# Keys of all forgetting heads made in and behind the first stage, output alone in the last stage

**Trace summary.** How to read it: one execution, slowest core, us unless ns; L and a number is a source line. 1 busy time by engine, 2 the same in 40 slices (tenths; PEclk the granted TensorE clock), 3 DMA queues, 4 the chain that set the end, 5 groups by cost and what they waited for, 6 DMA issues and landing times.

```text
span 520.7 us, 6121 instructions; the slowest of 8 cores (516.0 to 520.7 us)
## 1 busy us (share of the span) xinstructions
PE 479.1 (92%) x2324; PEld 321.7 (62%) x2324; DVE 289.3 (56%) x474; ACT 161.9 (31%) x265; POOL 104.7 (20%) x53
## 2 busy tenths in 40 slices
PE   4666998999977999999999999999999999999995
PEld 1445876776765875566657667664566677646641
DVE  3899798879898151232225699856365242442112
ACT  3833424452434410030113265421112211231112
POOL 0055766767855700000000000000000000000000
PEclk9979999999999899999999999999999999999998
DMA  7999999989999777999996999979999979978891
GB/s 224 327 342 337 313 282 306 290 274 323 313 321 305 243 216 246 323 342 320 334 292 191 313 338 328 323 253 297 318 312 283 318 269 316 305 261 283 284 309 51
DMA packets 47031, 151.33 MB, mean 291 GB/s; under 512 B 5477, under 2 KB 6261, under 8 KB 46492
## 3 DMA queue, kind: packets, MB, share of 16 engines
q1 hardware_dynamic: 46780, 150.68, 89.7%
q10 hardware_dynamic: 192, 0.27, 0.1%
q0 software_dynamic: 32, 0.01, 0.0%
HBM read 150.39 MB, written 0.55 MB: 290 GB/s over the span
## 4 chain that ended last, share of the span: by engine, by line
PE 66%; DMA 14%; DVE 10%; issue 5%; ACT 3%; POOL 1%; SPq 1%; DVEq 0%; ACTq 0%
PE bank L722 12%; PE bank L587 12%; DMA w_raw<-stream 12%; PE bank L589 10%; PE bank L588 10%; DVE w_raw L1144 6%; PE bank L743 6%; PE bank L733 3%; DMA x_sb<-x 3%; DVE w_lo L1090 2%; PE bank L859 1%; PE bank L756 1%; PE bank L632 1%; PE bank L635 1%; PE bank L809 1%
## 5 line engine op out<-in xcount | busy, mean ns | idle before, releaser
L908 ACT ACTIVATE w_hi<-w_raw 128x512 fp32r<-128x512 f32 (+6 forms) x91 | 72.9, 803 | 179.4 <-DMA w_raw<-stream 160.8
L1090 DVE TENSOR_TENSOR w_lo<-w_raw,w_hi 128x512 fp32r<-128x512 f32 (+2 forms) x60 | 51.8, 869 | 78.5 <-ACT w_hi L908 78.3
L1404 POOL TENSOR_TENSOR w_lo<-w_raw,w_hi 128x896 fp32r<-128x896 f32 (+5 forms) x31 | 74.7, 2411 | 54.8 <-ACT w_hi L908 54.8
L587 PE MATMUL bank<-w_hi,h_hi 128*128 128x512 f32 (+1 forms) x192 | 72.6, 378 | 0.0
L588 PE MATMUL bank<-w_lo,h_hi 128*128 128x512 f32 (+1 forms) x192 | 68.2, 355 | 0.0
L589 PE MATMUL bank<-w_hi,h_lo 128*128 128x512 f32 (+1 forms) x192 | 68.1, 355 | 0.0
L722 PE MATMUL bank<-w_raw,xo_mix 128*64 128x512 f32 (+2 forms) x288 | 65.8, 561 | 0.0
L587 PEld LDWEIGHTS bank<-w_hi,h_hi 128*128 128x128 f32 x192 | 36.0, 188 | 24.7 <-issue 16.6
L587 PE MATMUL bank<-h_hi,w_hi 128*128 128x512 f32 x112 | 45.0, 402 | 6.4 <-POOL w_lo L1404 2.5
L632 PE MATMUL bank<-h_hi,w_hi 128*128 128x512 f32 x112 | 31.7, 426 | 14.1 <-ACT h_hi L961 14.1
L589 PE MATMUL bank<-h_hi,w_lo 128*128 128x512 f32 x112 | 43.8, 391 | 0.0
(11 more groups left out here) (199 smaller groups left out, 623.9 us busy)
## 6 DMA issues: line engine op xcount, KB each, us to landing
w_raw<-stream SPq DMA_DIRECT2D x225, 512.0 KB, 7.4
w_raw<-stream SPq DMA_DIRECT2D x34, 256.0 KB, 5.6
w_raw<-stream SPq DMA_DIRECT2D x18, 448.0 KB, 6.5
x_sb<-x SPq DMA_DIRECT2D x4, 1024.0 KB, 11.9
w_raw<-stream SPq DMA_DIRECT2D x7, 320.0 KB, 6.7
w_raw<-stream SPq DMA_DIRECT2D x8, 274.0 KB, 4.9
w_raw<-stream SPq DMA_DIRECT2D x8, 262.0 KB, 5.3
w_raw<-stream SPq DMA_DIRECT2D x2, 384.0 KB, 7.9
```

What stands on the lines that cost most here:

```text
L587: pe.matmul(dst, a_hi, b_hi, start=first, stop=False)
L908: act.activation(split(w)[0], raw(w), ACT.Copy).then_inc(hi_done, 1)
L1090: dve.tensor_tensor(lo, raw(w), hi.bitcast(F32), ALU.subtract).then_inc(lo_done, 1)
L1404: pool.tensor_tensor(lo, raw(w), hi.bitcast(F32), ALU.subtract).then_inc(pool_lo, 1)
```

**Timings so far.**

| what | before |
|---|---|
| median of 3 runs (lowest to highest) | 525.74 us (525.29 to 529.18) |
| the profiled execution's own time | 522.57 us |
| its span, slowest core (all cores) | 520.7 us (516.0 to 520.7) |
| TensorE matmul busy | 479.1 us (92%) |
| VectorE busy | 289.3 us (56%) |
| ScalarE busy | 161.9 us (31%) |
| GpSimd busy | 104.7 us (20%) |
| moved by DMA, mean rate | 151.33 MB, 291 GB/s |
| chain that ended last | TensorE 66%, DMA 14%, VectorE 10%, issue 5%, ScalarE 3% |

**Task.**

```python
mod = c_act @ w_ada[l] + b_ada[l]
shift, scale, gate = jnp.split(mod, 3, axis=-1)
h = _rms_norm(x, pre_norm[l]) * (1.0 + scale[:, None]) + shift[:, None]
proj = h @ w_in[l]
(u_a, gb_a, gc_a, z_a, q_f, k_f, v_f, f_f, z_f,
 q_n, kc_n, vc_n, ks_n, vs_n, kw_n, vw_n, g_n, z_n) = _split_columns(proj)
y_a = _short_conv(u_a, gb_a, gc_a, conv_w[l])
y_f = _forgetting_attention(...)      # per head: softmax(q k^T * scale + cum_q - cum_k, causal) v
y_n = _native_sparse_attention(...)   # gated sum of compressed, selected and window attention
y = jnp.concatenate([y_a * jax.nn.silu(z_a), y_f * jax.nn.silu(z_f),
                     y_n * jax.nn.silu(z_n)], axis=-1) @ w_out[l]
x = x + gate[:, None] * _rms_norm(y, post_norm[l])
```

**Modification.** The keys of all 6 forgetting heads are now `early` tiles. The number of `early` pieces rises from 15 to 19, and the contraction tiles in them from 80 to 112: 89 (before 60) in the first stage and 23 (before 20) in its tail. The kind `tile` is gone. Six `ada` units of the gate stand in the tail of the first stage, and all the others are in front of the last stage, which has output units only. The panels of the forgetting queries come ahead of those of the convolution's second gate and `z_a`, and the output takes the sparse-attention tiles first.

The two heads of a score used to be two full-width matmuls with queries padded with zeros (`qf_apart`, `qn_apart`); now each writes its own 64 partitions of the bank. The product with `cum_T`, a float32 matmul, becomes two float32r ones, of the rounded value and of the rest. A panel of own rows holds two partial sums on partition halves; a matmul with a stacked identity turned and added them, now a transpose turns them and VectorE adds the halves, an instruction more.

```diff
-QN_LAST, GATE_PANEL, U_PANEL, GC_PANEL, GB_PANEL, ZA_PANEL = 2, 3, 4, 5, 7, 8
+QN_LAST, GATE_PANEL, U_PANEL, GC_PANEL, QF_LAST, GB_PANEL, ZA_PANEL = 2, 3, 4, 5, 8, 9, 10
...
-KF_EARLY = 4
+KF_EARLY = HF
 EARLY_TILES = [("kw", 1)] + [("kf", i) for i in range(KF_EARLY)]
-EARLY = [(3, 0, 0, 4), (4, 1, 0, 5), (5, 2, 0, 6), (6, 3, 0, 7), (7, 4, 0, 8),
-         (8, 0, 4, 9), (9, 1, 5, 10), (10, 2, 6, 11), (11, 3, 7, 12), (12, 4, 8, 13),
-         (15, 2, 11, 16), (KT, 0, 9, 16), (KT, 1, 10, 16), (KT, 3, 12, 16), (KT, 4, 13, 16)]
+EARLY = [(3, 0, 0, 4), (4, 1, 0, 5), (5, 2, 0, 6), (6, 3, 0, 7), (7, 4, 0, 8), (8, 5, 0, 8), (9, 6, 0, 8),
+         (10, 0, 4, 11), (11, 1, 5, 12), (12, 2, 6, 13), (13, 3, 7, 14), (14, 4, 8, 15), (15, 5, 8, 16),
+         (KT, 6, 8, 16), (KT, 0, 11, 16), (KT, 1, 12, 16), (KT, 2, 13, 16), (KT, 3, 14, 16), (KT, 4, 15, 16)]
+TAIL_BANKS = (6, 5, 4, 7, 6, 5)
...
-GATES_TAIL, GATES_A, GATES_B = 0, 4, 26
-GATES_OVER = 0.8
-
-OUT_ORDER = [*range(CT), *range(CT + HF, KT), *range(CT, CT + HF)]
+GATES_TAIL, GATES_A = 6, 10
+PANELS_OVER, GATES_OVER = 0.9, 0.9
+
+OUT_ORDER = [*range(CT + HF, KT), *range(CT), *range(CT, CT + HF)]
...
     units += spread_own(weave(panel(1) + panel(2), [u for j in range(QN_LAST + 1, NOP) for u in own(j)],
-                              gate(GATES_A, GATES_B), last_over=GATES_OVER))
-    units += weave([("out", (i, half), HALF) for i in range(OUT_SPLIT) for half in range(2)],
-                   [u for i in range(KF_EARLY, HF) for u in tile("kf", i)], gate(GATES_B, 2 * KT),
-                   over=[1.0, KF_OVER, GATES_END])
+                              gate(GATES_A, 2 * KT), over=[PANELS_OVER, 1.0, GATES_OVER]))
+    units += [("out", (i, half), HALF) for i in range(OUT_SPLIT) for half in range(2)]
     units += [("out", (i, half), HALF) for half in range(2) for i in range(OUT_SPLIT, KT)]
...
-                        mm = pe.matmul(TURNED[:, t * OWN:(t + 1) * OWN], src, stack[:, 0:OWN], start=True, stop=True)
+                        mm = pe.transpose(TURNED[:, t * P:(t + 1) * P], src, ident)
...
-                        pe.matmul(SCORE[:, :], qf_apart[:, h, :], keys_f(h), start=(half == 0), stop=False)
-                    mm = pe.matmul(SCORE[:, :], head_rows[:, p, :], cum_T[:, :], start=False, stop=True)
+                        pe.matmul(SCORE[half * OWN:(half + 1) * OWN, :], qf[:, h, :], keys_f(h), start=True, stop=False)
+                    pe.matmul(SCORE[:, :], head_rows[:, p, :], cum_T[:, 0, :], start=False, stop=False)
+                    mm = pe.matmul(SCORE[:, :], head_rows[:, p, :], cum_T[:, 1, :], start=False, stop=True)
...
-                        pe.matmul(SCORE[:, 0:n], qn_apart[:, 0, :], keys[0], start=True, stop=False)
-                        mm = pe.matmul(SCORE[:, 0:n], qn_apart[:, 1, :], keys[1], start=False, stop=True)
+                        for half in range(2):
+                            mm = pe.matmul(SCORE[half * OWN:(half + 1) * OWN, 0:n], qn[:, 2 * p + half, :], keys[half],
+                                           start=True, stop=True)
...
+                    qs = [(t, kind, i) for t, (kind, i) in enumerate(OWN_PANELS[j][2]) if kind != "z"]
+                    if qs:
+                        t, kind, i = qs[0]
+                        dst = (qn if kind == "qn" else qf)[:, i:i + len(qs), :]
+                        first_half, second_half = halves(t, len(qs))
+                        fence(dve.tensor_scalar(dst, first_half, SCALE, None, ALU.mult))
+                        ins = dve.scalar_tensor_tensor(out=dst, in0=second_half, scalar=SCALE, in1=dst,
+                                                       op0=ALU.mult, op1=ALU.add)
```

More of the change, by code:

```diff
@@ L91 @@
     (Z_N + 256, 512, [("z", CT + HF + i) for i in range(2, 6)]),
+    (Q_F, 512, [("qf", i) for i in range(4)]),
+    (Q_F + 512, 256, [("qf", 4), ("qf", 5)]),
     (GB_A, 512, [("gb", i) for i in range(CT)]),
     (Z_A, 512, [("z", i) for i in range(CT)]),
-    (Q_F, 512, [("qf", i) for i in range(4)]),
-    (Q_F + 512, 256, [("qf", 4), ("qf", 5)]),
 ]
-QN_LAST, GATE_PANEL, U_PANEL, GC_PANEL, GB_PANEL, ZA_PANEL = 2, 3, 4, 5, 7, 8
+QN_LAST, GATE_PANEL, U_PANEL, GC_PANEL, QF_LAST, GB_PANEL, ZA_PANEL = 2, 3, 4, 5, 8, 9, 10
 NOP = len(OWN_PANELS)
@@ L171, in load_order @@
     units += weave(gate(0, GATES_TAIL), early(KT))
-    def tile(name, i):
-        return [("tile", (name, i, k, 8), 8 * P) for k in (0, 8)]
     def panel(b):
@@ L237 @@
 CMP_AT = [last_of("cmp", lambda a, q=q: a[0] == q) for q in range(16)]
-KF_END = {i: last_of("tile", lambda a, i=i: a[1] == i) for i in range(KF_EARLY, HF)}
 POOL_W = list(range(N_FIRST))
 def is_split(kind, where):
-    return kind in ("first", "early", "tile", "panel") or kind == "own" and where[0] in (U_PANEL, GC_PANEL)
+    return kind in ("first", "early", "panel") or kind == "own" and where[0] in (U_PANEL, GC_PANEL)
 SPLIT_W = [w for w, u in enumerate(WEIGHTS) if is_split(*LOADS[u][:2])]
@@ L257 @@
 HALF_END = last_of("out", lambda a: a[1] == 0)
-CAUSAL_AFTER = WEIGHTS[OWN_END[-1]] + NRAW
+CAUSAL_AFTER = WEIGHTS[OWN_END[GC_PANEL]] + NRAW
 GATE_LAST = max(ADA)
 GATE_AT = min(w for w, u in enumerate(WEIGHTS) if u > GATE_LAST)
-H_END = max(w for w, u in enumerate(WEIGHTS) if LOADS[u][0] in ("panel", "tile"))
+H_END = max(w for w, u in enumerate(WEIGHTS) if LOADS[u][0] == "panel")
 JOBS = [(kind, p) for p in range(PAIRS) for kind in ("sel", "win", "cmp")] + [("fox", p) for p in range(PAIRS)]
@@ L297, in plan_tasks @@
         at(OWN_END[GC_PANEL] + TURN_LAG + TAKE + 1 + tap, "conv_tap", tap)
-    at(max(PANEL_END[2], OWN_END[-1]) + 1, "logf")
-    at(max(PANEL_END[2], OWN_END[-1]) + 6, "cum")
+    at(PANEL_END[2] + 1, "logf")
+    at(PANEL_END[2] + 6, "cum")
     at(OWN_END[ZA_PANEL] + TURN_LAG + TAKE + 4, "conv_y")
@@ L303, in plan_tasks @@
     for j, (kind, p) in enumerate(JOBS):
[L304 to L311, removed]
+        w = start + JOB_STEP * j
+        if kind == "fox":
+            w = max(w, max(PANEL_END[2], OWN_END[QF_LAST]) + 7 + JOB_STEP * p)
         at(w, "score", j)
@@ L389, in layer_program @@
         (xo_mix, own3), o_late = row([("xo_mix", [P, KT, HALO], F32), ("own3", [P, KT, HALO, 2], F32R)], o)
[L390 to L393, removed]
+        (cum_T, head_rows, causal), o = row(
+            [("cum_T", [HF, 2, S], F32R), ("head_rows", [HF, PAIRS, P], F32R), ("causal", [P, S], F32)],
+            end_of["own3"] - 4 * 2 * KT * HALO)
+        assert o <= o_late
+        o = o_late
         (vals,), o_mid = row([("vals", [P, ST, PW], F32)], o)
@@ L404, in layer_program @@
                                     ("hid", [P, CMP_HID], F32)], o_mid)
-        (yT, prob_T, prob, conv_z), o_s = row(
-            [("yT", [P, KT, OWN], F32), ("prob_T", [P, 2 * S + P], F32), ("prob", [P, 2, S], F32),
-             ("conv_z", [P, CT, OWN], F32)], o_mid)
+        (yT, prob_T, prob), o_s = row(
+            [("yT", [P, KT, OWN], F32), ("prob_T", [P, 2 * S + P], F32), ("prob", [P, 2, S], F32)], o_mid)
+        conv_z = yT[:, 0:CT, :]
         o = max(o_c, o_s, o_x)
-        (qn, qn_apart, qf_apart, zs, ze, staged, bias_t, kf_early, ks, kw), o = row(
-            [("qn", [P, HN, OWN], F32), ("qn_apart", [P, 2, P], F32), ("qf_apart", [P, HF, P], F32),
+        (u_T, conv_y), o_conv = row([("u_T", [P, CT, HALO], F32), ("conv_y", [P, CT, HALO], F32)], o)
+        qf = at("qf", [P, HF, OWN], F32, o)
+        w2 = at("w2", [P, 2, 2, HD], F32, o)
+        o = max(o_conv, -(-max(end_of["qf"], end_of["w2"]) // 32) * 32)
+        (qn, zs, ze, staged, bias_t, kf_early, ks, kw), o = row(
+            [("qn", [P, HN, OWN], F32),
              ("zs", [P, KT, OWN], F32), ("ze", [P, CT * OWN], F32), ("staged", [P, 2, S], F32),
@@ L460, in layer_program @@
                              "hi_done", "kv_act", "own_hi"))
-        tile_done, own_staged, z_exp, panel_act, hid_staged, hid_exp, p_exp, f_exp, f_ln, y_sqd, y_std = (
-            sem(n) for n in ("tile_done", "own_staged", "z_exp", "panel_act", "hid_staged", "hid_exp", "p_exp",
-                             "f_exp", "f_ln", "y_sqd", "y_std"))
+        own_staged, z_exp, panel_act, hid_staged, hid_exp, p_exp, f_exp, f_ln, cum_hi, y_sqd, y_std = (
+            sem(n) for n in ("own_staged", "z_exp", "panel_act", "hid_staged", "hid_exp", "p_exp",
+                             "f_exp", "f_ln", "cum_hi", "y_sqd", "y_std"))
         dve_seq, consts_set, diag_done, biases_done, vec_done, xn_done, own_normed, early_out, ada_used, lo_done, xT_dve, pe_set = (
@@ L472, in layer_program @@
             sem(n) for n in ("y_ready", "mix_read", "y_gained", "y_scale", "fin_done"))
-        apart_zero, pool_lo, h_ready, turned = (
-            sem(n) for n in ("apart_zero", "pool_lo", "h_ready", "turned"))
+        pool_lo, h_ready, turned = (sem(n) for n in ("pool_lo", "h_ready", "turned"))
         block = ctx.enter_context(nc.Block())
@@ L491, in keys_f @@
         def keys_f(i):
```

(71 more changed lines are left out.)

6 lines of the change are left out of this document (removed).

**Estimate beforehand.** The prediction took the stream to bound the kernel from 78 to 169 us and TensorE from 169 us on. It summed 525.7 - 31 (removed) + 10.5 (first stage and tail) + 6 (VectorE's sums, late stream) = 511 us, range 502 to 521.

**Effect.** The edit cost 1.5% of the run time.

The changed kernel takes 535.37 us (median of 4 runs, 532.45 to 550.18) against 525.51 us before; the ratio is 1.0148, with a 95% interval of 1.0093 to 1.0203. It is slower by about 1.5%. The run of 550.18 us is a slow one, in which the cores of one die had a lower granted clock; the ratios here compare fast runs only. The profiled execution took 535.23 us, with spans of 521.1 to 533.3 us by core; the cores lie 12 us apart, where before they lay 5 us apart.

What follows compares the result with a forecast made beforehand.

Steps and rivals of the forecast that it cites:

- the last stage loses the keys of two heads: Last stage: 96 float32r matmuls of heads 4 and 5 leave, at 0.229 us each, saving 22 us.
- the first stage takes them into idle time: First stage gains 87 matmuls, 20 us; TensorE's free 11.5 us leave 8.5; three tail tiles add 2: 10.5 us back.
- scores and turns get cheaper everywhere: Forgetting scores and products with the sums save 6 us together; turning four tiles saves 3.5 us over eight panels.
- that the gate units cost TensorE nothing: Six gate units leave the last stage; they were said to load the stream and VectorE, not TensorE; no time counted.
- The 6 us kept in reserve: 6 us added for VectorE's added sums and for last-stage time in which the stream is late.
- The rival that I had named: Nearly full first stage takes all 20 us, stream-bound output stage 10 us more: about 526 us; no chance of its own.

**Why the prediction was wrong.**

I predicted 511 us (502 to 521) and a chance of 0.79 for faster; it became 535 us. The sum had three parts: the last stage loses the keys of two heads, the first stage takes them into idle time, and scores and turns get cheaper everywhere. In what follows the middle is the stretch from the first panel of the core's own rows to the first output unit, and the last stage is what comes behind it, up to the end of the output; their lengths are medians of the eight cores in one profiled execution of each kernel, good to 1 or 2 us.

**The step that failed: that the gate units cost TensorE nothing.** I wrote that they "load the stream and VectorE, not TensorE", looked only at the last stage that they left, and gave no cost to the six that came into the tail of the first stage. There they close a circle through VectorE, which works in order. VectorE stood twice at the rest `w_lo` of a unit of the next panel. For 6.15 us it waited until ScalarE had rounded the first unit, with a loaded gate unit unread behind it, so that its slot could not be loaded again and the stream came to a stop. For 6.59 us it then waited for the second unit, whose transfer could start only when VectorE had read the gate units ahead of it. The stream fell to a DMA share of 0.54 for 39 us (rows below), and TensorE stood for 11.1 us, 8.8 to 11.1 us on every core, before its first own panel. This is why the kernel got slower instead of staying level: with only VectorE's order changed, so that it read all gate units and did all sums of the tail ahead of any `w_lo` of the next panel, the kernel took 526.04 us, a ratio of 0.9987 (0.9946 to 1.0028) to the kernel before instead of 1.0148. That kernel is called the changed kernel without the stall below. With the six gate units taken out of the tail instead, it was 1.0014 (0.998 to 1.0048). The same six gate units moved into the tail of the kernel before, with no key moved, made that kernel slower by 0.9% (0.5 to 1.2%); there TensorE stood only 0.7 to 2.6 us, so most of that cost is not this stall, and its cause stays open.

The stall is about 9 of the 24 us between forecast and result. Without it the kernel took 526 us, still outside the range of 502 to 521: up to the first own panel it lost 20.0 us where I had forecast 10.5, and the middle was 6.6 us longer where I had forecast it 5 us shorter. The 6 us kept in reserve covered part of that. These two sums failed as well.

The busy time of the changed kernel's tail and of the handover to the own panels, core 4:

```profile
182.00:221.00 39.00, 28.26 (x124) 22.77 (x122) 15.97 (x25) 7.11 (x12) 9.90 (x8) 0.93 0.54 153
```

and of the same stretch of time in the changed kernel without the stall, core 5:

```profile
182.00:221.00 39.00, 35.84 (x157) 27.38 (x157) 18.38 (x26) 8.54 (x16) 10.63 (x8) 0.96 0.69 210
```

**The first stage and its tail: the mechanism was right, the size off.** I expected 22 us of matmuls added and 11.5 us of them hidden in TensorE's idle time, 10.5 us in all. Without gate units in the tail the first own panel starts 16.2 us later than before, so only about 6 us were hidden. The trace says why: from 78 to 104 us, where no piece is added, TensorE is idle for 3.0 us before and 3.3 us after, as idle as ever; from 104 to 169 us its idle time goes from 8.5 to 2.1 us, and that is all there was to take. I had counted idle time that lies ahead of the first added piece (that piece comes at contraction tile 8, at 113.8 us in the changed kernel). The rows of the kernel before (core 3), then of the changed one (core 4):

```profile
78.00:104.00 26.00, 23.01 (x99) 18.13 (x98) 22.09 (x24) 11.70 (x21) 18.11 (x8) 1.00 0.96 298
104.00:169.00 65.00, 56.48 (x239) 43.90 (x239) 56.67 (x64) 27.88 (x47) 44.07 (x20) 1.00 0.97 307
```

```profile
78.00:104.00 26.00, 22.74 (x98) 17.71 (x97) 23.92 (x24) 11.05 (x21) 17.93 (x8) 1.00 0.99 306
104.00:169.00 65.00, 62.92 (x272) 50.15 (x271) 51.75 (x58) 26.77 (x42) 43.52 (x19) 1.00 0.96 287
```

**The middle: expected 5 us shorter, came 9.2 us longer.** The cheaper turns and scores are there: in the chain of waits of the changed kernel, turning four tiles takes 0.59 us (1.03 before), the two heads of a forgetting score 0.86 to 1.08 us (1.92 before), the products with the sums 0.42 us for the first of the two, which replaces one of 1.05 us (both together take 0.66 us in the timeline, not half of 1.05).

```profile
477.79 0.69 DVE cum_T L1348
478.61 1.08 PE bank L786 x4
479.69 0.42 PE bank L787
...
496.99 0.86 PE bank L786 x4
497.85 0.42 PE bank L787
```

But TensorE's busy time in the middle did not fall (245.3 of 248.1 us before, 245.3 of 255.5 us without the stall): the running sum, the gate's row and the first forgetting score, which used to stand in the last stage, now stand in the middle. And the middle had become bound by the stream, which I had not looked for there. The 74.4 MB that it loads are the same in both kernels, but the ring no longer runs ahead: from 247 to 286 us the stream had rests before the change, at a DMA share of 0.86, and has none without the stall, at 1.00. The row of the kernel before, then of the changed kernel without the stall:

```profile
247.00:286.00 39.00, 39.00 (x211) 24.47 (x211) 13.34 (x29) 8.00 (x15) 0.00 (x0) 1.00 0.86 273
```

```profile
247.00:286.00 39.00, 37.96 (x190) 22.00 (x186) 11.82 (x25) 5.90 (x11) 0.00 (x0) 1.00 1.00 327
```

With half of the own panels' weights not loaded, the changed kernel without the stall went from a ratio of 0.9987 to 0.9878, and the same cut in the kernel before changed nothing (0.9992, 0.9972 to 1.0012). Without the stall the middle was 6.6 us longer than before, and the cut gave about 4.5 us of that back. Part of what it gave back is a wait of TensorE for VectorE, 1.7 to 3.6 us by core, where VectorE again stood at a `w_lo` whose unit was still under way. For the 2.1 us left the traces show a wait of 1.8 us ahead of the gate's row, one of the jobs moved into the middle; it is there on every core with and without the cut, and not in the kernel before. No run takes it away. Nor does a run test the new orders of panels and of output units by themselves.

**The last stage: the sum came out, in part by luck.** I expected 22 us less for the keys and about 4 us less for the scores in it, with a few us lost to the stream. It went from 71.5 to 44.5 us. The keys are gone as forecast, but two sizes that I had not counted offset each other. TensorE's busy time there fell by 29 us, from 71.1 to 42.2 us, as the jobs that now stand in the middle left it too. And the stream bounds it now: with half of the output's weights not loaded it took 40.4 instead of 45.2 us.

Two heads on two halves of the partitions take 0.86 to 1.08 us where two full-width matmuls took 1.92 us. In the trace the records of the two heads start in pairs, 6 to 8 ns apart (at 496.82 and 496.83 us), so the two run side by side. The Trainium skill, TensorEngine Tiling (Array Packing), section "Key Properties", states that different tiles can execute their matmuls in parallel; the trace agrees.

The rival that I had named (the first stage takes the whole 20 us, the output stage loses 10 us to the stream, 526 us) gives the time of the changed kernel without the stall, 526.04 us. Its first part came close: the first own panel starts 16.2 us later without gate units in the tail and 20.0 us later with them. But its 10 us lost to the stream in the output stage were about 5, and the middle, which it did not name, was 6.6 us longer; that the two times agree is in part luck. The changed kernel is that, plus the stall in the tail.

**What to carry to other kernels.**

When a unit is moved in a stream that feeds a ring of slots, ask who frees its slot and what that engine waits for just before. If the engine that frees slots also waits for a later unit of the same stream, each such wait can cost a full transfer (here 5.9 us from the freed slot to the landing), and it holds up every unit behind it in the ring; let it first do everything that frees slots. Idle time of an engine can take only work whose inputs are there at that time, so count it from the first added piece on. And work pushed out of a stage bound by TensorE is worth its full time only until the stream binds that stage: here the DMA share was already 0.87 to 0.97 in the three stretches read before the change.

**What the runs showed of the hardware.**

Behind the idle 11.1 us TensorE's clock was low: its first four matmuls took 1.98 us, where four such matmuls take 1.08 us at 242.65 us. The granted clock was 0.50 from 217 to 220 us, the lower of its two levels (1.2 GHz instead of 2.4), while TensorE stood (it had stood since 210.3 us), and 0.81 over the 13 us from 221 to 234 us, where it worked again. The rows are from the timeline and from the busy time by stretch of the changed kernel, core 4.

```profile
221.38 1.98 PE L702 MATMUL bank<-w_raw,xo_mix 128*64 128x512 f32 x4 [11.12 <-DVE kf_early L1135]
...
242.65 1.08 PE L702 MATMUL bank<-w_raw,xo_mix 128*64 128x512 f32 x4
```

```profile
217.00:220.00 3.00, 0.00 (x0) 0.00 (x0) 3.00 (x5) 0.00 (x0) 0.00 (x0) 0.50 0.56 90
221.00:234.00 13.00, 12.62 (x52) 7.03 (x52) 2.09 (x3) 0.63 (x1) 0.00 (x0) 0.81 0.92 228
```

The Trainium skill, TensorE: Matmul & The Clock Gate, Part 1 (The HAM clock gate), states that the clock drops to half when TensorE has been idle; the trace agrees. The stall thus costs more than the time it lasts, but not much more. By these rows an estimate: 13 us at 0.81 lose at most 2.5 us against the full clock. And in the changed kernel without the stall (core 5), where TensorE still stood for 3.2 us, the clock dipped too, to 0.50 for 3 us:

```profile
211.00:214.00 3.00, 3.00 (x9) 2.34 (x8) 1.41 (x2) 0.63 (x1) 0.00 (x0) 0.50 0.84 158
```

That is 1.5 us lost by the same estimate, so of the 9.3 us between the two kernels about 1 us is the clock, by this estimate.

VectorE's reduction of a gate unit (128x1024) took 1.34 us from 204 us on, where GpSimd was idle, and 2.15 us at 192.26 us, where GpSimd was making `w_lo`. Means of 1.78 to 2.31 us in the first stage of the changed kernel, with GpSimd at work for most of the time, point the same way; it was not tested.
